# Transposed keys and gated tiles by DMA in two of three blocks, and an output projection that waits per row block

## The chip, the cores and the metric

The kernel runs on the 8 cores of one Trainium2 chip. Each core computes its own sequences and no core waits for another. The metric is the device time of the slowest core in microseconds, and a comparison is between the kernel before and the kernel with the change.

## The reference

One layer of a hybrid encoder. Each core has one new stream of 2048 tokens and four running streams of 64 tokens, width 1024.

```
q, k, v, g, cb, cc, cx, gr, gc = split(x @ w_in)           # 11264 columns
q, k = rotary(q), rotary(k) / 16                           # 4 heads of 256, values of 512
per chunk of 64 tokens and head:
  o = (q k^T * intra) v + (q S) * inter
  S = S * carry + (k * upd)^T v
r = (silu(g) * o / rms(o)) @ w_ret_out
c = (cb * conv3(cc * cx)) @ w_conv_out
m = sigmoid(gr) * r + sigmoid(gc) * c
h = LayerNorm(alpha * x + m @ w_o)
y = LayerNorm(alpha * h + (silu(h w_up_a) * (h w_up_b)) @ w_down)
```

## The kernel before

The 2304 tokens of a core are worked in three blocks s = 0, 1, 2 of 768 tokens, that is, six tiles t of 128 tokens, and two chunks of three tiles. In blocks 1 and 2 tile 0 holds running streams (kind 1). Keys and queries are computed with channels on the partitions (kT, qT), values and gates with tokens on the partitions.

One list, `steps()`, is the order of work for every engine. Each of TensorE, ScalarE, VectorE, GpSimd and SyncE (SP) walks through the same list and issues what it has to do at each step, after the semaphore waits that this step needs. A queue is in order, so an instruction that waits holds all that comes later on that engine. `Plan` walks through the list too and hands out the eight PSUM banks in turn (`take` and `give`) and the twelve places for weight blocks, which GpSimd's queue loads ahead.

A block goes through these stages:
- **Retention**, per head h and tile t: G (gate projection), KT (the tile's keys turned so that tokens are on the partitions), S (scores), O (the output: scores times values, plus queries times the carried state in bf16, Sbf), U (the update of the state by keys and values), `gated` (VectorE's product of O, its norm and the gate), OT (the gated tile turned so that channels are on the partitions). Between them TensorE computes the next head's K, Q and V, or the first convolution steps in head 3. VectorE rotates K and Q (`rope`).
- **Convolution** (CV), **merge** (M: GR, GC, R, CO; VectorE writes row block c of mT), **output projection** OUT(t, half) with LayerNorm (`lnb`) and the turned result HT, then the MLP (UP, DN, `fin`).

What the change touches:
- KT: TensorE transposes both halves of the tile's keys into a bank (line 769), ScalarE scales them by the decay into kp (line 926), and U reads kp (line 813). kp has two places, by t.
- OT: tiles in `BYDMA` = (1, 2, 3, 4) are written by `gated` into one of eight slots of ogd (line 1131) and turned by a DMA transpose from SP (line 1330) into goT, which R reads. Tiles 0 and 5 are transposed by TensorE (line 802) and copied by ScalarE (line 950). The slots lie over the LayerNorm parameters, which are loaded after the last transposes of a block.
- OUT waits for row block 7 of mT, the last, of its chunk, and then does eight matmuls, one per row block (line 856). It stands close behind the merge of the second chunk, written out by hand in `steps()`:

```
yield from [gr6, gc6, O(0, 0), O(0, 1), r6, L(0), co6, O(1, 0), gr7, O(1, 1), L(1), gc7, O(2, 0), T(0), O(2, 1), r7, co7, L(2),
            O(3, 0), T(1), O(3, 1), O(4, 0), L(3), O(4, 1), T(2), ("next", s), L(4), O(5, 0), e0[0], O(5, 1), ...
```

Of the kernel before, what the change touches and what calls it, by code (L numbers as in the profile page):

```python
# [9 lines left out]
BF16 = mybir.dt.bfloat16  # L10
# [7 lines left out]
H = 4  # L18
# [139 lines left out]
BYDMA = (1, 2, 3, 4)  # L158
# [3 lines left out]
def og_slot(h, t):  # L162

    return (4 * h + BYDMA.index(t)) % 8

# [138 lines left out]
class Plan:  # L304
# [72 lines left out]
    def visit(self, st):  # L377
# [21 lines left out]
        elif k in ("KT", "S", "HT") or k == "OT" and a[2] not in BYDMA:  # L399
# [106 lines left out]
def build_program(cdec):  # L506
# [43 lines left out]
    with es:  # L550
# [29 lines left out]
        STAT = sbuf("stat", 1024)  # L580
        P = [es.enter_context(nc.psum_tensor(f"P{i}", [128, 512], F32)) for i in range(8)]
# [8 lines left out]
        kp = View(KP, 0, 2, 256, BF16)  # L590
        mT = View(MT, 0, 8, TS, BF16)
# [43 lines left out]
        squared = signal("squared")  # L635
        state_cast = signal("state_cast")
# [28 lines left out]
        turned = [landing(f"turned{i}") for i in range(8)]  # L665
        y_out = [landing(f"y{t}") for t in range(NT)]
# [32 lines left out]
        def turned_by(s, h, t):  # L699

            if t in BYDMA:
                return turned[og_slot(h, t)].ev((s, h, t))
            return taken(("OT", s, h, t))

# [10 lines left out]
        def tensor_program(pe):  # L715
# [10 lines left out]
            for st in order:  # L726
# [36 lines left out]
                elif k == "KT":  # L763
# [33 lines left out]
                elif k == "OT" and st[3] not in BYDMA:  # L797
# [6 lines left out]
                elif k == "U":  # L804
                    _, s, h, t = st
                    pe.wait_ge(*taken(("KT", s, h, t)))
# [41 lines left out]
                elif k == "OUT":  # L848
                    _, s, t, nh = st
                    pe.wait_ge(*merged.ev((s, 7, chunk(t))))  # L850
                    ps = bank(st)
                    for kh in range(2):
                        pe.wait_ge(*loaded(s, ("O", nh, kh)))
                        wk = wv(s, ("O", nh, kh), 4)
                        for i in range(4):
                            mm = pe.do.matmul(ps[:, :], mT(4 * kh + i, t * 128, t * 128 + 128), wk(i), start=(kh == 0 and i == 0), stop=(kh == 1 and i == 3))  # L856
# [35 lines left out]
        def scalar_program(act):  # L892
# [9 lines left out]
            for st in order:  # L902
# [12 lines left out]
                elif k == "G":  # L915
# [5 lines left out]
                    act.do.activation(out=gg(t % 3), in_=P[plan.bank[st]][:, :], func=AF.Silu).then_inc(free[plan.bank[st]], 1)  # L921
                elif k == "KT":
# [21 lines left out]
                elif k == "OT" and st[3] not in BYDMA:  # L944
# [39 lines left out]
        def vector_program(dve):  # L984
# [6 lines left out]
            def rope(s, h, w, ci):  # L991
# [5 lines left out]
                dve.wait_ge(*cs_in[ci].ev(s))  # L997
                dve.wait_ge(*made(g1))
# [79 lines left out]
            for st in order:  # L1078
# [39 lines left out]
                elif k == "gated":  # L1118
# [3 lines left out]
                    if t in BYDMA:  # L1122
                        n = s * H + h - 2
                        if n >= 0:
                            dve.wait_ge(*turned[og_slot(h, t)].ev((n // H, n % H, t)))
# [309 lines left out]
```

## Time and profile before

| | |
|---|---|
| three timed runs, us | 1599.43, 1608.16, 1796.48 (median 1608.16) |
| profiled execution, us | 1597.17 |
| its span on the slowest core, us | 1595.9 (the cores: 1592.4 to 1595.9) |
| TensorE busy | 1565.0 us, 98% |
| VectorE, ScalarE, GpSimd busy | 52%, 27%, 16% |
| mean granted TensorE clock | 0.997 to 0.999 of full speed, by core |

Busy shares say how much of the span an engine worked, not whether it was waited for. The chain that ended last says that, and the list of waits says where. The profile's line numbers are those of the kernel before.

### The profile page before, as it was taken

What the parts mean: (1) busy time and instruction counts of PE and PEld (TensorE: products, weight loads), DVE (VectorE), ACT (ScalarE), POOL (GpSimd) and SP (SyncE); (2) the same over time, 40 slices, a digit from 0 to 9 for tenths busy, and PEclk for the clock granted to TensorE, in tenths of its full rate; (3) what the DMA queues carried; (4) which work ended last, traced back from release to release, by engine and by line L of the source; (5) the groups of instructions that cost most, each with busy time, mean ns of one, the idle gap of its engine ahead of it and who ended that gap; (6) DMA issues with size and microseconds to landing.
All of it is one profiled execution on the core that took longest, in us unless ns stands there. A gap on an engine that the chain in (4) does not pass through costs nothing.

```text
span 1595.9 us, 26991 instructions; the slowest of 8 cores (1592.4 to 1595.9 us)
## 1 busy us (share of the span) xinstructions
PE 1565.0 (98%) x9118; PEld 865.7 (54%) x9118; DVE 823.6 (52%) x1528; ACT 429.1 (27%) x857; POOL 253.8 (16%) x468
## 2 busy tenths in 40 slices
PE   5999999999999999999999999999999999999997
PEld 2555566655664455556665566444555566556654
DVE  2566672256222866668324732276666842473226
ACT  1555511112110055552111211005555221121100
POOL 1122211011011222221101210022222110111101
PEclk9999999999999999999999999999999999999999
DMA  9998999999999784337323643257545542235311
GB/s 187 190 187 191 170 238 226 220 241 215 205 221 239 174 271 144 121 116 214 106 67 117 177 146 103 53 132 246 159 133 132 177 135 92 94 118 159 106 41 79
DMA packets 100308, 253.05 MB, mean 159 GB/s; under 512 B 34384, under 2 KB 36048, under 8 KB 100176
## 3 DMA queue, kind: packets, MB, share of 16 engines
q0 software_dynamic: 40752, 149.70, 41.6%
q1 hardware_dynamic: 58848, 100.58, 20.9%
q8 instruction: 78, 1.28, 0.3%
q10 hardware_dynamic: 576, 1.05, 0.2%
q14 instruction: 54, 0.44, 0.1%
HBM read 237.88 MB, written 65.58 MB: 190 GB/s over the span
## 4 chain that ended last, share of the span: by engine, by line
PE 95%; DMA 3%; DVE 1%; issue 1%; POOL 0%; DVEq 0%; ACTq 0%; POOLq 0%; SPq 0%
PE P L873 22%; PE P L761 15%; PE P L822 12%; PE P L845 12%; PE P L882 9%; PE P L834 8%; PE P L740 7%; PE P L856 4%; PE P L813 2%; PE P L795 2%; DMA sb_W<-wb 1%; PE P L785 1%; DMA sb_cst<-cs 1%; DMA sb_RA<-wb 1%; PE P L769 1%
## 5 line engine op out<-in xcount | busy, mean ns | idle before, releaser
L873 PE MATMUL P<-sb_R,sb_W 128*128 128x384 bf16 x2112 | 345.7, 326 | 0.0
L873 PEld LDWEIGHTS P<-sb_R,sb_W 128*128 128x128 bf16 x2112 | 206.3, 98 | 136.0 <-issue 0.6
L761 PE MATMUL P<-sb_W,sb_xT 128*128 128x512 bf16 x1104 | 255.0, 379 | 0.0
L822 PE MATMUL P<-sb_xT,sb_W 128*128 128x384 bf16 x1152 | 196.0, 326 | 0.0
L761 PEld LDWEIGHTS P<-sb_W,sb_xT 128*128 128x128 bf16 x1104 | 106.7, 98 | 125.3 <-issue 2.8
L1246 POOL DMA_DIRECT2D sb_W<-w x174 | 95.7, 551 | 455.2 <-PE P L873 190.3
L740 PE MATMUL P<-sb_xT,sb_W 128*128 128x384 bf16 x768 | 144.3, 334 | 15.4 <-ACT sb_xT L909 14.2
L1151 DVE TENSOR_TENSOR sb_scr<-P,sb_scr 128x384 f32<-128x384 f32 x96 | 53.5, 557 | 197.2 <-PE P L834 165.6
L822 PEld LDWEIGHTS P<-sb_xT,sb_W 128*128 128x128 bf16 x1152 | 111.6, 98 | 74.9 <-issue 0.8
L982 ACT ACTIVATE sb_scr<-P 128x384 f32<-128x384 f32 x132 | 64.8, 491 | 265.1 <-PE P L873 265.0
L845 PE MATMUL P<-sb_xT,sb_W 128*128 128x384 bf16 x768 | 133.1, 326 | 0.0
L834 PE MATMUL P<-sb_RA,sb_W 128*128 128x384 bf16 x768 | 132.6, 326 | 0.0
L974 ACT ACTIVATE sb_scr<-P 128x384 f32<-128x384 f32 x96 | 46.8, 491 | 268.0 <-DVE sb_mT L1155 210.4
L740 PEld LDWEIGHTS P<-sb_xT,sb_W 128*128 128x128 bf16 x768 | 73.6, 99 | 67.1 <-issue 23.5
L1246 POOL DMA_DIRECT2D sb_W<-wb x104 | 57.0, 555 | 323.2 <-DMA w<-sb_W 160.4
L1093 DVE TENSOR_TENSOR sb_sTm<-P,sb_maskt 128x128 bf16<-128x128 f32 x72 | 20.9, 290 | 163.0 <-PE P L777 163.0
L845 PEld LDWEIGHTS P<-sb_xT,sb_W 128*128 128x128 bf16 x768 | 75.2, 98 | 50.3
L834 PEld LDWEIGHTS P<-sb_RA,sb_W 128*128 128x128 bf16 x768 | 75.1, 98 | 50.3
L914 ACT ACTIVATE sb_hset<-P 128x512 bf16<-128x512 f32 x72 | 42.9, 596 | 204.2 <-PE P L761 179.4
L957 ACT ACTIVATE sb_Sbf<-sb_St 128x512 bf16<-128x512 f32 x104 | 63.7, 630 | 76.9 <-DVE sb_St L1116 70.9
L1185 DVE TENSOR_TENSOR sb_mT<-P,sb_scr 128x384 bf16<-128x384 f32 x48 | 26.8, 557 | 98.0 <-PE P L873 98.0
L1116 DVE SCALAR_TENSOR_TENSOR sb_St<-sb_St,P 128x512 f32<-128x512 f32 x120 | 77.0, 683 | 0.2 <-issue 0.2
(102 smaller groups left out, 1765.3 us busy)
## 6 DMA issues: line engine op xcount, KB each, us to landing
sb_W<-w POOLq DMA_DIRECT2D x174, 512.0 KB, 5.2
sb_W<-wb POOLq DMA_DIRECT2D x104, 512.0 KB, 16.5
w<-sb_W SPq DMA_DIRECT2D x87, 512.0 KB, 27.2
sb_xres<-xp SPq DMA_DIRECT2D x16, 512.0 KB, 11.1
sb_xres<-sret SPq DMA_DIRECT2D x16, 512.0 KB, 6.9
ss_o<-sb_xres SPq DMA_DIRECT2D x16, 512.0 KB, 3.8
yp<-sb_RA SPq DMA_DIRECT2D x15, 512.0 KB, 4.9
sb_lnp<-lnp SPq DMA_DIRECT2D x12, 512.0 KB, 7.0
```

The source lines that it names most:

```text
L740: mm = pe.do.matmul(ps[:, 0:CW], wk(kc, hf * 128, hf * 128 + 128), xT[ci](kc), start=(kc == 0), stop=(kc == 7))
L761: mm = pe.do.matmul(ps[:, :], xT[chunk(t)](4 * kh + i, *xcols(t)), wk(i), start=(kh == 0 and i == 0), stop=(kh == 1 and i == 3))
L822: mm = pe.do.matmul(ps[:, 0:CW], wk(kc, c % 2 * 128, c % 2 * 128 + 128), xT[ci](kc), start=(kc == 0), stop=(kc == 7))
L834: mm = pe.do.matmul(ps[:, 0:CW], wk(i, c % 2 * 128, c % 2 * 128 + 128), goT[ci](8 * kh + i), start=(kh == 0 and i == 0), stop=(kh == 1 and ...
L845: mm = pe.do.matmul(ps[:, 0:CW], wk(kc, c % 2 * 128, c % 2 * 128 + 128), cvT(kc, ci * CW, ci * CW + CW) if name == "CO" else xT[ci](kc), s ...
L856: mm = pe.do.matmul(ps[:, :], mT(4 * kh + i, t * 128, t * 128 + 128), wk(i), start=(kh == 0 and i == 0), stop=(kh == 1 and i == 3))
L873: mm = pe.do.matmul(ps[:, 0:CW], wk(kc, j % 2 * 128, j % 2 * 128 + 128), hT(kc, ci * CW, ci * CW + CW), start=(kc == 0), stop=(kc == 7))
L882: mm = pe.do.matmul(ps[:, :], zT[j](0, t * 128, t * 128 + 128), wv(s, key, 4)(row), start=(i == 0), stop=(i == NJ - 1))
L957: act.do.activation(out=Sbf(a + hf), in_=St(2 * h + hf), func=AF.Copy).then_inc(*state_cast.up((s, h, t + 1)))
L982: act.do.activation(out=into_scratch(st), in_=P[plan.bank[st]][:, 0:CW], func=AF.Silu).then_inc(free[plan.bank[st]], 1)
L1116: dve.do.scalar_tensor_tensor(out=St(a), in0=St(a), scalar=float(cdec[0, h]), in1=P[plan.bank[g]][:, :], op0=ALU.mult, op1=ALU.add).then_i ...
L1246: pool.do.dma_start(out=View(WR, place * 4096, 1, 2048, BF16)(0), in_=source[BLK[key]]).then_inc(*w_in[place].up((s, key)))
```

## The change

Three parts.
1. **Keys.** In blocks 1 and 2 KT is no TensorE step any more and takes no bank. After the rotation of a chunk of keys SP issues two DMA transposes, one for each half of the head's channels, that write three tiles into a new buffer kd. That is four DMA transposes a head. SP first waits until ScalarE has read the last tile of that chunk for the head before (`keyed`), as kd holds one head. ScalarE scales from kd into kp, after the landing of both halves and after the U of two tiles before, and U waits for `keyed`.
2. **Gated tiles.** In blocks 1 and 2 all six tiles of a head go through ogd and a DMA transpose. The eight slots are handed out by a running count (`TURNS`), and `gated` waits for the landing of the transpose eight tiles earlier.
3. **OUT** waits before each of its matmuls for that matmul's row block of mT, and no longer at its start for the last.


```
-BYDMA = (1, 2, 3, 4)
+def by_dma(s):
+    return (1, 2, 3, 4) if s == 0 else tuple(range(NT))
 NEARLY = 6
...
-def og_slot(h, t):
-    return (4 * h + BYDMA.index(t)) % 8
+TURNS = [(s, h, t) for s in range(NST) for h in range(H) for t in by_dma(s)]
+def og_slot(s, h, t):
+    return TURNS.index((s, h, t)) % 8
+def og_before(s, h, t):
+    i = TURNS.index((s, h, t)) - 8
+    return TURNS[i] if i >= 0 else None
...
             return [(a[0], (k, a[1], 0)), (a[0], (k, a[1], 1))]
-        elif k in ("KT", "S", "HT") or k == "OT" and a[2] not in BYDMA:
+        elif k == "KT" and a[0] > 0:
+            pass
+        elif k in ("KT", "S", "HT") or k == "OT" and a[2] not in by_dma(a[0]):
             self.take(st)
...
         STAT = sbuf("stat", 1024)
+        KD = sbuf("kd", NT * 512)
         P = [es.enter_context(nc.psum_tensor(f"P{i}", [128, 512], F32)) for i in range(8)]
...
         kp = View(KP, 0, 2, 256, BF16)
+        kd = View(KD, 0, 2 * NT, 128, BF16)
+        kd_half = [kd.full.rearrange("p (t two) b -> p two t b", two=2)[:, hf] for hf in range(2)]
         mT = View(MT, 0, 8, TS, BF16)
...
         squared = signal("squared")
+        keyed = signal("keyed")
         state_cast = signal("state_cast")
...
         turned = [landing(f"turned{i}") for i in range(8)]
+        k_turned = [[landing(f"k_turned{ci}{hf}") for hf in range(2)] for ci in range(2)]
         y_out = [landing(f"y{t}") for t in range(NT)]
...
-            if t in BYDMA:
-                return turned[og_slot(h, t)].ev((s, h, t))
+            if t in by_dma(s):
+                return turned[og_slot(s, h, t)].ev((s, h, t))
             return taken(("OT", s, h, t))
+        def keys_ready(s, h, t):
+            return keyed.ev((s, h, t)) if s > 0 else taken(("KT", s, h, t))
+        def two_tiles_before(s, h, t):
+            n = (s * H + h) * NT + t - 2
+            return n // (H * NT), n // NT % H, n % NT
...
                     mm.then_inc(full[plan.bank[st]], 1)
-                elif k == "KT":
+                elif k == "KT" and st[1] == 0:
                     _, s, h, t = st
...
                     mm.then_inc(full[plan.bank[st]], 1)
-                elif k == "OT" and st[3] not in BYDMA:
+                elif k == "OT" and st[3] not in by_dma(st[1]):
                     _, s, h, t = st
...
                     _, s, h, t = st
-                    pe.wait_ge(*taken(("KT", s, h, t)))
+                    pe.wait_ge(*keys_ready(s, h, t))
                     pe.wait_ge(*taken(("V", s, h, t)))
...
                     _, s, t, nh = st
-                    pe.wait_ge(*merged.ev((s, 7, chunk(t))))
                     ps = bank(st)
...
                         for i in range(4):
+                            pe.wait_ge(*merged.ev((s, 4 * kh + i, chunk(t))))
                             mm = pe.do.matmul(ps[:, :], mT(4 * kh + i, t * 128, t * 128 + 128), wk(i), start=(kh == 0 and i == 0), stop=(kh == 1 and i == 3))
...
                     act.do.activation(out=gg(t % 3), in_=P[plan.bank[st]][:, :], func=AF.Silu).then_inc(free[plan.bank[st]], 1)
+                elif k == "KT" and st[1] > 0:
+                    _, s, h, t = st
+                    before = ("U", *two_tiles_before(s, h, t))
+                    for hf in range(2):
+                        act.wait_ge(*k_turned[chunk(t)][hf].ev((s, h)))
+                        for vi in range(1 + kind(before[1], before[3])):
+                            act.wait_ge(*made((*before, hf, vi)))
+                    act.do.activation(out=kp(t % 2), in_=kd.full[:, 2 * t:2 * t + 2, :], func=AF.Identity, scale=vec(kind(s, t), h, h + 1)).then_inc(*keyed.up((s, h, t)))
                 elif k == "KT":
...
                     act.do.activation(out=junk(0), in_=P[plan.bank[st]][:, :], func=AF.Square, accum_out=stat(0, c, c + 1)).then_inc(*squared.up((s, h, t)))
-                elif k == "OT" and st[3] not in BYDMA:
+                elif k == "OT" and st[3] not in by_dma(st[1]):
                     _, s, h, t = st
...
                 dve.wait_ge(*cs_in[ci].ev(s))
+                n = s * H + h - 2
+                if w == "K" and n >= H:
+                    for hf in range(2):
+                        dve.wait_ge(*k_turned[ci][hf].ev((n // H, n % H)))
                 dve.wait_ge(*made(g1))
...
                     c = rs(s, h, t)
-                    if t in BYDMA:
-                        n = s * H + h - 2
-                        if n >= 0:
-                            dve.wait_ge(*turned[og_slot(h, t)].ev((n // H, n % H, t)))
-                        out = ogd(og_slot(h, t))
+                    if t in by_dma(s):
+                        if og_before(s, h, t):
+                            dve.wait_ge(*turned[og_slot(s, h, t)].ev(og_before(s, h, t)))
+                        out = ogd(og_slot(s, h, t))
                     else:
...
                     sp.do.dma_start(out=haloT.flat, in_=halo_d[:, :]).then_inc(*halo_in.up(0))
+                elif k == "rope" and st[1] > 0 and st[3] == "K":
+                    _, s, h, _, ci = st
+                    n = s * H + h - 1
+                    if n >= H:
+                        sp.wait_ge(*keyed.ev((n // H, n % H, 3 * ci + 2)))
+                    sp.wait_ge(*roped.ev((s, h, "K", ci)))
+                    for hf in range(2):
+                        sp.do.dma_start_transpose(out=kd_half[hf][:, 3 * ci:3 * ci + 3], in_=kT[h % 2](hf, ci * CW, ci * CW + CW)).then_inc(*k_turned[ci][hf].up((s, h)))
                 elif k == "ldSs":
...
                     load_cs(st[1], st[2])
-                elif k == "OT" and st[3] in BYDMA:
+                elif k == "OT" and st[3] in by_dma(st[1]):
                     _, s, h, t = st
...
                     sp.wait_ge(*taken(("O", s, h, t)))
-                    sp.do.dma_start_transpose(out=goT[chunk(t)]((4 * h, 4 * h + 4), *xcols(t)), in_=ogd(og_slot(h, t))).then_inc(*turned[og_slot(h, t)].up((s, h, t)))
+                    sp.do.dma_start_transpose(out=goT[chunk(t)]((4 * h, 4 * h + 4), *xcols(t)), in_=ogd(og_slot(s, h, t))).then_inc(*turned[og_slot(s, h, t)].up((s, h, t)))
                 elif k == "U" and kind(st[1], st[3]) == 1:
...
                     if i == 0:
-                        for h in (2, 3):
-                            for t in BYDMA:
-                                sp.wait_ge(*turned[og_slot(h, t)].ev((s, h, t)))
+                        for g in [g for g in TURNS if g[0] == s][-8:]:
+                            sp.wait_ge(*turned[og_slot(*g)].ev(g))
                     else:
```

How this looks in the queues. In the rows P is a PSUM bank, sb_hset keys, queries and values, sb_idb the identity, sb_kd the new buffer and sb_lnp the ogd slots. On TensorE, block 1, head 0, from behind U of tile 0 on, before:

```order
L761 MATMUL P<-sb_W,sb_xT 128x512 x8
L769 MATMUL P<-sb_idb,sb_hset 128x128 x2
L740 MATMUL P<-sb_xT,sb_W 128x384 x8
L785 MATMUL P<-sb_hset,sb_sTm 128x512
L795 MATMUL P<-sb_Sbf,sb_hset 128x512 x2
L802 MATMUL P<-sb_idb,sb_og 128x128 x4
L740 MATMUL P<-sb_xT,sb_W 128x384 x8
L777 MATMUL P<-sb_hset 128x128 x2
L813 MATMUL P<-sb_hset,sb_kp 128x512 x2
L761 MATMUL P<-sb_W,sb_xT 128x512 x8
L769 MATMUL P<-sb_idb,sb_hset 128x128 x2
```

With the change:

```order
L789 MATMUL P<-sb_W,sb_xT 128x512 x8
L768 MATMUL P<-sb_xT,sb_W 128x384 x8
L813 MATMUL P<-sb_hset,sb_sTm 128x512
L823 MATMUL P<-sb_Sbf,sb_hset 128x512 x2
L768 MATMUL P<-sb_xT,sb_W 128x384 x8
L805 MATMUL P<-sb_hset 128x128 x2
L841 MATMUL P<-sb_hset,sb_kp 128x512 x2
L789 MATMUL P<-sb_W,sb_xT 128x512 x8
L768 MATMUL P<-sb_xT,sb_W 128x384 x8
```

The KT pairs and the four OT transposes are gone, all else keeps its order; the line numbers are those of the new file. On TensorE at OUT(3,0) of block 0, with the waits, before:

```order
L834 MATMUL P<-sb_RA,sb_W 128x384 [waits taken_5]
L834 MATMUL P<-sb_RA,sb_W 128x384 x15
L845 MATMUL P<-sb_R,sb_W 128x384 [waits taken_1]
L845 MATMUL P<-sb_R,sb_W 128x384 x7
L856 MATMUL P<-sb_W,sb_mT 128x512 [waits merged,taken_2]
L856 MATMUL P<-sb_W,sb_mT 128x512 x7
L863 MATMUL P<-sb_idb,sb_gg 128x128 [waits h_cast,taken_0]
```

With the change:

```order
L862 MATMUL P<-sb_RA,sb_W 128x384 [waits taken_5]
L862 MATMUL P<-sb_RA,sb_W 128x384 x15
L873 MATMUL P<-sb_R,sb_W 128x384 [waits taken_1]
L873 MATMUL P<-sb_R,sb_W 128x384 x7
L884 MATMUL P<-sb_W,sb_mT 128x512 [waits taken_2]
L884 MATMUL P<-sb_W,sb_mT 128x512 x5
L884 MATMUL P<-sb_W,sb_mT 128x512 [waits merged] x2
L891 MATMUL P<-sb_idb,sb_gg 128x128 [waits h_cast,taken_0]
```

The wait for `merged` moved from the first matmul to the last two. On SP, block 1, head 0, from the load of a state to the last gated tile of the head, before:

```order
L1292 DMA sb_xres<-sret 128x2x512 [waits landed_So00,landed_So01]
L1292 DMA sb_xres<-sret 128x2x512
L1330 DMA_TRANSPOSE sb_RA<-sb_lnp 128x4x128 [waits landed_y0,landed_y1,landed_y2,taken_2]
L1330 DMA_TRANSPOSE sb_RA<-sb_lnp 128x4x128 [waits taken_5]
L1330 DMA_TRANSPOSE sb_RA<-sb_lnp 128x4x128 [waits landed_y3,landed_y4,landed_y5,taken_6]
L1330 DMA_TRANSPOSE sb_RA<-sb_lnp 128x4x128 [waits taken_5]
L1336 DMA ss_o<-sb_xres 128x2x512 [waits taken_6,taken_3]
L1336 DMA ss_o<-sb_xres 128x2x512 [waits taken_2,taken_1]
```

With the change:

```order
L1331 DMA sb_xres<-sret 128x2x512 [waits landed_So00,landed_So01]
L1331 DMA sb_xres<-sret 128x2x512
L1364 DMA_TRANSPOSE sb_kd<-sb_hset 128x3x128 [waits keyed,roped]
L1364 DMA_TRANSPOSE sb_kd<-sb_hset 128x3x128
L1377 DMA_TRANSPOSE sb_RA<-sb_lnp 128x4x128 [waits landed_y0,landed_y1,landed_y2,taken_0]
L1377 DMA_TRANSPOSE sb_RA<-sb_lnp 128x4x128 [waits taken_3]
L1364 DMA_TRANSPOSE sb_kd<-sb_hset 128x3x128 [waits keyed,roped]
L1364 DMA_TRANSPOSE sb_kd<-sb_hset 128x3x128
L1377 DMA_TRANSPOSE sb_RA<-sb_lnp 128x4x128 [waits taken_1]
L1377 DMA_TRANSPOSE sb_RA<-sb_lnp 128x4x128 [waits landed_y3,landed_y4,landed_y5,taken_3]
L1377 DMA_TRANSPOSE sb_RA<-sb_lnp 128x4x128 [waits taken_2]
L1377 DMA_TRANSPOSE sb_RA<-sb_lnp 128x4x128 [waits taken_6]
```

Two key transposes now stand ahead of gated tile 0 and two behind tile 1, each pair behind `keyed` and `roped`, and tiles 0 and 5 have joined the others.

## Rows read from the trace of the kernel before

**Rows 1.** The page: busy engines and the chain that ended last
```profile
PE 1565.0 (98%) x9118; PEld 865.7 (54%) x9118; DVE 823.6 (52%) x1528; ACT 429.1 (27%) x857; POOL 253.8 (16%) x468
...
PE 95%; DMA 3%; DVE 1%; issue 1%; POOL 0%; DVEq 0%; ACTq 0%; POOLq 0%; SPq 0%
```

**Rows 2.** Table by stage: busy us (instructions), clock, DMA share, GB/s
```profile
40.00:206.00 166.00, 166.00 (x954) 87.78 (x953) 104.76 (x206) 84.96 (x177) 34.02 (x73) 1.00 1.02 184
...
562.00:729.00 167.00, 166.98 (x966) 86.58 (x964) 109.63 (x224) 88.77 (x180) 35.32 (x73) 1.00 0.54 166
```

**Rows 3.** The list of what TensorE waited for: total, times, longest
```profile
PE P L856 <- DVE sb_mT L1155: 4.8, 3, 1.6
...
PE P L740 <- DMA sb_W<-wb: 1.2, 2, 0.7
```

**Rows 4.** Instructions on the tile idb: duration min/median/max ns
```profile
L769 PE MATMUL P<-sb_idb,sb_hset x144: 219/219/219, 45.8 to 1237.5; 128*128 128x128 bf16 x144
```

**Rows 5.** Timeline of TensorE, block 1, heads 0 and 1: start, length
```profile
571.45 1.89 PE L761 MATMUL P<-sb_W,sb_xT 128*128 128x512 bf16 x8
573.17 0.28 PE L769 MATMUL P<-sb_idb,sb_hset 128*128 128x128 bf16 x2
573.28 1.46 PE L740 MATMUL P<-sb_xT,sb_W 128*128 128x384 bf16 x8
...
575.23 0.39 PE L802 MATMUL P<-sb_idb,sb_og 128*128 128x128 bf16 x4
575.45 1.46 PE L740 MATMUL P<-sb_xT,sb_W 128*128 128x384 bf16 x8
...
577.29 1.89 PE L761 MATMUL P<-sb_W,sb_xT 128*128 128x512 bf16 x8
...
580.65 0.59 PE L795 MATMUL P<-sb_Sbf,sb_hset 128*128 128x512 bf16 x2
...
611.33 1.89 PE L761 MATMUL P<-sb_W,sb_xT 128*128 128x512 bf16 x8
```

**Rows 6.** Timeline around OUT(3,0) of block 1
```profile
880.22 0.56 DVE L1155 TENSOR_TENSOR sb_mT<-sb_scr 128x384 bf16<-128x384 f32 x1
...
881.03 1.89 PE L856 MATMUL P<-sb_W,sb_mT 128*128 128x512 bf16 x8 [1.58 <-DVE sb_mT L1155]
...
901.69 1.28 DVE L1076 SCALAR_TENSOR_TENSOR sb_gg<-sb_RA,sb_stat,sb_lnp 128x1024 bf16<-128x1024 f32 x1 [0.18 <-DVE sb_RA L1073]
...
904.88 0.61 PE L863 MATMUL P<-sb_idb,sb_gg 128*128 128x128 bf16 x8
```

**Rows 7.** Timeline, loop with the keys' rotation, block 1 head 0
```profile
571.33 2.48 DVE L1103 SCALAR_TENSOR_TENSOR sb_xres<-sb_xres,P 128x512 f32<-128x512 f32 x4
...
575.78 0.55 DVE L1003 TENSOR_TENSOR sb_scr<-P,sb_cst 128x384 f32<-128x384 f32 x1
...
576.94 0.54 DVE L1006 TENSOR_TENSOR sb_hset<-sb_scr 128x384 bf16<-128x384 f32 x1
...
578.38 1.23 ACT L957 ACTIVATE sb_Sbf<-sb_St 128x512 bf16<-128x512 f32 x2 [1.71 <-DVE sb_St L1116]
...
582.76 0.29 DVE L1093 TENSOR_TENSOR sb_sTm<-P,sb_maskt 128x128 bf16<-128x128 f32 x1 [0.23 <-PE P L777]
```

**Rows 8.** Timeline of ScalarE, kp steps, block 1, heads 0 and 1
```profile
593.78 0.47 ACT L926 ACTIVATE sb_kp<-P,sb_vec 128x256 bf16<-128x256 bf16 x1
...
600.97 0.47 ACT L926 ACTIVATE sb_kp<-P,sb_vec 128x256 bf16<-128x256 bf16 x1
...
619.88 0.47 ACT L926 ACTIVATE sb_kp<-P,sb_vec 128x256 bf16<-128x256 bf16 x1
```

**Rows 9.** DMA transposes of line 1330: issue ns, landing us, block 0 then 1
```profile
DMA to landing us min/median/max: 2.4/13.3/35.4
...
L1330 SPq DMA_TRANSPOSE sb_RA<-sb_lnp x16: 1174/1184/1912, 585.2 to 721.1; - x16
...
DMA to landing us min/median/max: 2.4/4.1/7.3
```

## The prediction

> **What bounds the kernel now.** I read the page's busy times first: TensorE is busy for 98% of the span and the chain that ended last is 95% TensorE [rows 1]. So the time is the sum of what TensorE's queue costs, plus its few waits. The table by stage then shows that in the retention stage of block 1 (562 to 729 us) TensorE is busy for 166.98 of 167 us, VectorE for 110 and ScalarE for 89, at a granted clock of 1.00 [rows 2]. Nothing but TensorE work sets the end there, and an instruction taken out of its queue is a gain as long as no new wait appears. The list of TensorE's waits shows the exceptions. Behind the first loads of the program they are the three for mT, 4.8 us in total, one before an output projection in each block, and 1.2 us for weights [rows 3].
>
> **The transposes that leave TensorE.** Per tile of blocks 1 and 2 the key transpose KT is two transposes, 2 x 4 x 6 = 48 tiles. OT is four transposes, and those for t = 0 and t = 5 leave: 2 x 4 x 2 = 16 tiles. That is 96 + 64 = 160 transposes, at a duration of 219 ns each [rows 4]; the 96 of KT are two thirds of the 144 in that row, and block 0 keeps the others. The duration isn't the price, since matmuls overlap. The price is the distance between starts: KT starts at 573.17 and what follows at 573.28, so two transposes cost 0.11 us. OT starts at 575.23 and its successor at 575.45, so four cost 0.22 us [rows 5]. Their weight loads, 98 ns each, cost nothing beyond it: the eight 128x512 matmuls ahead take 573.17 - 571.45 = 1.72 us, or 0.216 each, and the order of starts has no gap at the transposes. Hence 48 x 0.11 = 5.3 us and 16 x 0.22 = 3.5 us, **8.8 us** together.
>
> **The output projection.** Before OUT(3,0) TensorE idles 1.58 us, because it waits for mT's last row block, which VectorE writes from 880.22 to 880.78 [rows 6]. By the new waits it needs rows 0 to 6 first, and those adds stand before the projection's first tiles in VectorE's order, so they are long done. TensorE reached this place at about 881.03 - 1.58 = 879.45, and seven matmuls at 0.216 us fill 1.51 us. The eighth then starts near 880.96, after the data. In the three blocks that is 3 x 1.5 = **4.5 us**. The other OUT steps didn't wait, so their extra waits cost nothing visible. What is late next? VectorE is dense afterwards. The last norm of this stretch ends at 901.69 + 1.28 = 902.97 and TensorE's HT of that tile starts at 904.88, so there is 1.9 us of slack. If TensorE moves by 1.5 us and VectorE not at all, 0.4 us is left. That holds, narrowly. I bound the term by 0 and 3 x 1.58 = 4.7 us and take 4.5.
>
> **What the removal triggers on VectorE and ScalarE.** In the loop with the keys' rotation VectorE runs without a pause from 571.33 to about 582.53, and its next wait for TensorE is only 0.23 us [rows 7]. The removed work between U(0) and S(3) is two KTs and one OT, 0.44 us. So VectorE can fall 0.2 us behind there. TensorE's nearest need for it is the state copy for O(2): ScalarE ends it at 578.38 + 1.23 = 579.61 [rows 7], TensorE uses it at 580.65 [rows 5], which leaves 1.0 us, and 0.6 us after the change. ScalarE keeps its kp step: it now reads SBUF instead of a bank, for some 0.47 us as now [rows 8]. It loses 16 copies of OT. The banks that KT and OT no longer take let each other bank rest longer. I followed the reuse step by step through a head: the tightest new one is G(3) on the bank of the second half of the keys, freed at 575.78 + 0.55 = 576.33, and used by G near 577.29 - 0.33 [rows 5, 7]; 0.6 us is left. All of this costs **nothing**.
>
> **What it adds on SP and the DMA.** SP gets 32 key transposes and 16 more of gated tiles. One takes SP 1.18 us to issue and lands in 4.1 us, at most 7.3, in block 1 [rows 9]. Per head there are ten, 12 us of SP in a head of 40 us. The keys have a deadline. For head 1, chunk 0 is rotated by 576.94 + 0.54 = 577.48 and its first kp is at 600.97: 23.5 us. Chunk 1's two DMAs wait for two things: the rotation, and the last kp of the head before, which frees kd and ends at 593.78 + 0.47 = 594.25. Their first reader is the kp at 619.88: 25.6 us [rows 7, 8]. Two issues and the slowest landing, 2.4 + 7.3, are 9.7 us. That leaves 14 us. Behind that wait SP holds the transposes of the gated tiles 2 and 3, some 9 us late at worst; their slots are needed again eight tiles later, some 50 us, and the merge needs them after the head's convolutions. VectorE's waits for slots and for the keys of two heads before are met long before. For block 1's first head the rotation lies before V(0..5) of that head and SP then also issues the y stores after it: 2.4 us of delay at most, on a queue that nobody waits for at that place.
>
> The other cost is traffic: 32 x 96 KB and 16 x 128 KB are 5.2 MB more of small packets in two stages; in block 1 its DMA share is 0.54. Block 0 did the same stage at a share of 1.02 and TensorE was busy for 166.0 of 166 us [rows 2], so even full DMA engines starve nobody who prefetches like this. I bound the effect by 0 and by 5 us (ten late landings of a weight block at half a microsecond, the 1.2 us over two waits of [rows 3] being the only such waits now) and take 0.
>
> **A page against the change.** On the trace a transpose costs TensorE 0.054 us of start distance [rows 5]. The Trainium skill, page "VectorE: DVE Perf Modes", section "The three transpose paths", gives 390 ns on TensorE against 1309 ns by DMA for a 128x128 tile, and its rules prefer TensorE wherever a PSUM destination is acceptable. By those figures (an estimate from that page) the moved 160 tiles would be 62 us of TensorE time saved against 209 us of DMA work added. No row here has an isolated transpose by DMA; one of four tiles in 4.1 us or less is cheaper than that, and it runs beside TensorE rather than on it.
>
> **The sum.** 5.3 + 3.5 + 4.5 = 13.3 us. The profiled execution took 1597.17 us, so its like after the change takes 1583.9. The three timed runs were 1599.43, 1608.16 and 1796.48, so 2.3 and 11 us above it for the two undisturbed ones. I add 4 us, nearer to the first, and predict **1588**. Against the profiled execution the gain is 0.8%. A difference under 2% counts as no change here.
>
> **Rivals.**
> (A) The output wait only moves to the norm and HT behind it, so the 4.5 us return. For it: the 0.4 us of slack. Against it: VectorE, once TensorE delivers earlier, moves a little too. 1588 + 4.5 = 1592.5. Chance 0.10.
> (B) The keys land late and TensorE stalls at U: slower than before. Block 0's landings had a median of 13.3 us and a maximum of 35.4 with full DMA engines [rows 9]. With 35.4 for each, 2.4 + 35.4 = 37.8 us stands against 23.5 and 25.6, so each of the 12 half heads (2 blocks, 3 heads that are rotated inside the stage, 2 chunks) stalls some 13 us: 159 us, about 1747. The stall begins at a landing of 21 to 23 us. It passes 2% at (32 + 13) / 12 = 3.8 us each, that is, landings of some 26 us. Against it: a DMA share of 0.54 and landings of 7.3 us at the most. Chance 0.03.
> (C) Small new waits (a bank, a state copy, a weight block, the kp chain) eat half or all of the 8.8 us, and perhaps 5 more: 1592 to 1602. Against it: the slacks above. Chance 0.09.
> (D) Each transpose gives back its whole duration of 219 ns [rows 4]: 160 x 0.219 = 35.0 us instead of 8.8, 1588 - 26.2 = 1562, faster by over 2%. Against it: the start distances. Chance 0.02.
> (E) TensorE's stream doesn't change, since the transposes stay. The written-out order excludes it, chance 0.
>
> **Chances and range.** The forecast has 0.75, and it, A and C are all within 2%. Faster by over 2% 0.02, slower 0.04 (B, and 0.01 for a stall that I don't see), within 2% 0.94. The range takes in the state of the machine (the profiled level 1584 less 0.3% of spread is 1579; the upper of the two undisturbed runs is 11 us above, 1595), A on top of it (1599.5) and part of C: 1578 to 1602.
>
> **What the new profile would show.** TensorE: no transposes by idb in the loops of blocks 1 and 2, and the distance from one head to the next down from 39.9 us to about 39.9 - 6 x 0.11 - 2 x 0.22 = 38.8. Before OUT(3,0) the wait goes to under 0.1 us, and HT(5) doesn't wait. SP: ten transposes a head, landing in 3 to 8 us. ScalarE: kp never waits for k_turned. The DMA share of both stages rises to 0.6 to 0.8. I am wrong if TensorE waits at U for kp, at O for Sbf or at HT for h_cast, or if the loops shorten by more than the start distances say.

## The result

| | before | after |
|---|---|---|
| median of 20 executions, us | 1601.18 (1596.51 to 1922.12) | 1590.69 (1582.9 to 1906.67) |
| profiled execution, us | 1597.17 | 1583.77 |
| its span on the slowest core, us | 1595.9 | 1582.5 |

The ratio after to before is **0.993, interval 0.991 to 0.995**. Executions in which a whole die ran at a lower clock count in the medians of the tables and in their highest values, and are left out of the ratios, of the core medians and of every count of compared executions. The change makes the kernel 0.7% faster. The forecast was 1588, range 1578 to 1602, no change of 2%. The two profiled executions differ by 13.4 us, and the sum of the prediction was 13.3.

The page of the kernel after. TensorE is still busy for 98%, and the chain that ended last is still TensorE's [rows 1]:

```profile
PE 1550.3 (98%) x8875; PEld 854.9 (54%) x8958; DVE 822.4 (52%) x1528; ACT 422.0 (27%) x841; POOL 257.5 (16%) x468
...
PE 93%; DMA 4%; DVE 1%; issue 1%; POOL 1%; DVEq 0%; ACTq 0%; POOLq 0%; SPq 0%
```

The matmul count is below the weight loads' 8958 because this core's trace lacks 83 matmul records. So the difference to the 1565.0 us of [rows 1], 15 us, overstates the work that left. On the six cores whose records are complete in both traces TensorE is busy for 1554.5 us on average, against 1563.7 before: 9.2 us less. A head of work is measured by its starts below for the same reason.

The same table by stage as [rows 2], the retention stages of blocks 0, 1 and 2:

```profile
40.00:206.00 166.00, 165.11 (x941) 87.94 (x957) 104.37 (x206) 84.09 (x177) 34.02 (x73) 1.00 0.98 187
562.00:727.00 165.00, 163.78 (x887) 83.61 (x901) 111.57 (x233) 86.07 (x174) 37.61 (x75) 1.00 0.64 180
1077.00:1241.00 164.00, 162.77 (x879) 82.84 (x894) 110.35 (x228) 85.97 (x173) 36.60 (x73) 1.00 0.71 189
```

From its first update U to its last, block 1 took 152.9 us before (570.8 to 723.7) and takes 148.9 now (569.1 to 718.0). The granted clock stays at 1.00, and the DMA share of block 1's stage rises from 0.54 to 0.64. The list of what TensorE waited for, total, times and longest, answers to [rows 3]. The wait for mT is gone. New behind the first loads of the program is the line at L901:

```profile
PE P L768 <- ACT sb_xT L937: 11.5, 3, 8.6
PE P L768 <- DMA sb_xT<-xT: 2.2, 1, 2.2
PE P L768 <- DVE sb_W L1123: 2.2, 1, 2.2
PE P L901 <- DVE sb_RA L1200: 1.6, 1, 1.6
PE P L768 <- DMA sb_W<-wb: 1.1, 2, 0.6
```

The timeline of TensorE at the place of [rows 5]. The eight matmuls of L789 (L761 before) are followed by L768 (L740) with no transpose between:

```profile
569.74 1.89 PE L789 MATMUL P<-sb_W,sb_xT 128*128 128x512 bf16 x8
571.47 1.46 PE L768 MATMUL P<-sb_xT,sb_W 128*128 128x384 bf16 x8
...
608.51 1.24 PE L789 MATMUL P<-sb_W,sb_xT 128*128 128x512 bf16 x5
```

A head now takes 608.51 - 569.74 = 38.77 us. It took 611.33 - 571.45 = 39.88. The difference is 1.11 us, and six KTs and two OTs at the start distances of the prediction are 6 x 0.11 + 2 x 0.22 = 1.10.

The timeline around OUT(3,0) of block 1, the place of [rows 6]:

```profile
873.55 1.80 PE L884 MATMUL P<-sb_W,sb_mT 128*128 128x512 bf16 x7
...
874.27 0.56 DVE L1194 TENSOR_TENSOR sb_mT<-sb_scr 128x384 bf16<-128x384 f32 x1
...
875.22 0.61 PE L891 MATMUL P<-sb_idb,sb_gg 128*128 128x128 bf16 x8
```

OUT now starts 0.7 us *before* the add that writes the last row block. The row shows seven of the eight matmuls, running beside the add, and the transposes that follow start 1.67 us after OUT did, with no idle time noted before them. The norm at the tight spot behind it has room too:

```profile
895.26 1.28 DVE L1116 SCALAR_TENSOR_TENSOR sb_gg<-sb_RA,sb_stat,sb_lnp 128x1024 bf16<-128x1024 f32 x1 [0.18 <-DVE sb_RA L1113]
...
897.40 0.61 PE L891 MATMUL P<-sb_idb,sb_gg 128*128 128x128 bf16 x8
```

It ends at 896.54, so 0.86 us of slack is left where 0.4 was forecast.

SP's DMA transposes, with issue in ns and landing in us. First the keys' (L1364) in block 1's stage, then the gated tiles' (L1377) there, then those of the keys of block 1's first head, which are issued while block 0 still runs its MLP (the answers to [rows 9]):

```profile
L1364 SPq DMA_TRANSPOSE sb_kd<-sb_hset x12: 1178/1215/1427, 584.0 to 670.8; - x12
...
DMA to landing us min/median/max: 2.3/5.1/6.5
...
L1377 SPq DMA_TRANSPOSE sb_RA<-sb_lnp x24: 1188/1212/2104, 587.0 to 721.1; - x24
...
DMA to landing us min/median/max: 2.4/4.3/6.5
...
L1364 SPq DMA_TRANSPOSE sb_kd<-sb_hset x4: 1179/1273/1619, 522.2 to 547.7; - x4
...
DMA to landing us min/median/max: 2.4/11.6/20.9
```

### The profile page after: what moved, and what is told of

Same layout as the page of the kernel before. It is cut to its first block, busy times and chain, and to the rows that moved or that the text cites. A ratio compares the mean times of both kernels' runs of the same rounds, so it can differ in the third digit from the quotient of the medians.

```text
span 1582.5 us, 26769 instructions; the slowest of 8 cores (1579.0 to 1582.5 us)
## 1 busy us (share of the span) xinstructions
PE 1550.3 (98%) x8875; PEld 854.9 (54%) x8958; DVE 822.4 (52%) x1528; ACT 422.0 (27%) x841; POOL 257.5 (16%) x468
## 4 chain that ended last, share of the span: by engine, by line
PE 93%; DMA 4%; DVE 1%; issue 1%; POOL 1%; DVEq 0%; ACTq 0%; POOLq 0%; SPq 0%
PE P L901 21%; PE P L789 15%; PE P L850 12%; PE P L873 12%; PE P L910 9%; PE P L768 8%; PE P L862 8%; PE P L884 3%; PE P L841 2%; PE P L823 2%; DMA sb_xres<-xp 2%; DMA sb_xT<-xT 1%; PE P L813 1%; DMA sb_W<-wb 1%; PE P L778 1%
## 5 line engine op out<-in xcount | busy, mean ns | idle before, releaser
L901 PE MATMUL P<-sb_R,sb_W 128*128 128x384 bf16 x2112 | 346.0, 326 | 1.7 <-DVE sb_RA L1200 1.6
L901 PEld LDWEIGHTS P<-sb_R,sb_W 128*128 128x128 bf16 x2112 | 205.7, 98 | 138.7 <-issue 3.2
L789 PE MATMUL P<-sb_W,sb_xT 128*128 128x512 bf16 x1080 | 251.0, 379 | 1.6
L789 PEld LDWEIGHTS P<-sb_W,sb_xT 128*128 128x128 bf16 x1104 | 107.0, 98 | 128.2 <-issue 2.8
L768 PE MATMUL P<-sb_xT,sb_W 128*128 128x384 bf16 x768 | 143.5, 333 | 16.9 <-ACT sb_xT L937 11.5
L768 PEld LDWEIGHTS P<-sb_xT,sb_W 128*128 128x128 bf16 x768 | 74.3, 99 | 76.8 <-issue 25.7
L1133 DVE TENSOR_TENSOR sb_sTm<-P,sb_maskt 128x128 bf16<-128x128 f32 x72 | 20.9, 290 | 155.7 <-PE P L805 155.7
```

What stands on the lines that cost most here:

```text
L768: mm = pe.do.matmul(ps[:, 0:CW], wk(kc, hf * 128, hf * 128 + 128), xT[ci](kc), start=(kc == 0), stop=(kc == 7))
L789: mm = pe.do.matmul(ps[:, :], xT[chunk(t)](4 * kh + i, *xcols(t)), wk(i), start=(kh == 0 and i == 0), stop=(kh == 1 and i == 3))
L901: mm = pe.do.matmul(ps[:, 0:CW], wk(kc, j % 2 * 128, j % 2 * 128 + 128), hT(kc, ci * CW, ci * CW + CW), start=(kc == 0), stop=(kc == 7))
```

## The experiments

Four kernels each do a part of the change. The medians of whole executions turned out blurred by an effect that the third group of runs explains: in part of the executions one or two cores are 8 to 12 us longer. So beside each ratio I give the median over all cores of all compared executions, which a few late cores don't move. Set against the kernel before on the same chip, it is the sharper measure: the kernel before gave 1594.2, 1593.9 and 1593.9 in its three sets of executions, the changed kernel 1580.8, 1580.6 and 1581.0.

### Each part by itself

**OUT's waits alone**, the rest as before:

```
-                    pe.wait_ge(*merged.ev((s, 7, chunk(t))))
...
+                            pe.wait_ge(*merged.ev((s, 4 * kh + i, chunk(t))))
```

> The kernel before with the per-row-block wait of OUT alone, in all three blocks. Theory (the terms are real and add up, each is work or a wait that leaves TensorE's queue): 3 x 1.5 = 4.5 us less than before, ratio about 0.997, and no TensorE wait before OUT(3,0); the distance between heads of blocks 1 and 2 stays 39.9 us. Rival (the wait only moves behind OUT, to the norm and HT): the span stays within 1 us of before and HT or UP shows a wait of about 1.5 us. Second question, the wide spread of the changed kernel's times (a core at 1588 to 1594 us in many executions): if the earlier OUT causes it, single cores here lie some 10 us above the others too.

**Both kinds of transposes alone**: the changed kernel with OUT's old wait.

```
+                    pe.wait_ge(*merged.ev((s, 7, chunk(t))))
...
-                            pe.wait_ge(*merged.ev((s, 4 * kh + i, chunk(t))))
```

> The changed kernel with OUT's old wait: keys and gated tiles by DMA in blocks 1 and 2. Theory: 5.3 + 3.5 = 8.8 us less than before, ratio about 0.9945, span of a typical core about 1585; TensorE's three waits of 1.58 us before OUT(3,0) are there again. Rival (new small waits eat part of it): 3 to 6 us less. If the added DMA transposes cause the wide spread, single cores here lie some 10 us above the others.

**Keys alone**: as the last one, and gated tiles as before.

```
-    return (1, 2, 3, 4) if s == 0 else tuple(range(NT))
+    return (1, 2, 3, 4)
```

> Only the keys of blocks 1 and 2 by DMA: tiles 1 to 4 of the gated ones by DMA as before, OUT waits as before. Theory: 48 x 0.11 = 5.3 us less than before, a head 0.66 us shorter (39.9 to 39.2). Rival (each transpose gives back its whole duration of 219 ns): 96 x 0.219 = 21 us less. Rival (keys land late): TensorE waits before U.

**Gated tiles alone**: OUT's old wait, and KT stays a TensorE step in all blocks.

```
-        elif k == "KT" and a[0] > 0:
-            pass
...
-                elif k == "KT" and st[1] == 0:
+                elif k == "KT":
```

> Only the gated tiles 0 and 5 of blocks 1 and 2 by DMA, keys and OUT as before. Theory: 16 x 0.22 = 3.5 us less than before, a head 0.44 us shorter. Rival (whole duration): 64 x 0.219 = 14 us less.

Then the whole change again, on another chip, beside the runs of the next part:

> The changed kernel again, beside the next three on the same chip. Theory (two levels: the undisturbed level 13 us under the undisturbed level of before, and executions in which one core stalls in block 0's retention, because a DMA transpose issued or landed late there; this code is that of before): undisturbed cores at 1578 to 1583 us, and cores at 1588 to 1596 us with one wait of TensorE before 135 us into the span, the same in before some 13 us higher. Rival (the changed kernel's own stages 1 and 2 cause the second level): a long wait of TensorE behind 560 us in a slow core.

| kernel | median, us | ratio and interval | core median, us | less than before | term of the sum |
|---|---|---|---|---|---|
| before (same chip) | 1600.33 | | 1594.2 | | |
| OUT's waits | 1602.85 | 0.999, 0.996 to 1.001 | 1589.3 | 4.9 | 4.5 |
| keys | 1600.0 | 0.998, 0.995 to 1.001 | 1588.8 | 5.4 | 5.3 |
| gated tiles | 1593.82 | 0.996, 0.994 to 0.998 | 1590.3 | 3.9 | 3.5 |
| both transposes | 1598.05 | 0.998, 0.995 to 1.000 | 1585.2 | 9.0 | 8.8 |
| the whole change, again | 1594.18 | 0.994, 0.992 to 0.997 | 1580.6 | 13.3 | 13.3 |

(The last row stands against its own kernel before, core median 1593.9.) Every term came out within half a microsecond. The keys and the gated tiles (9.3) add up to the pair (9.0), and the pair and OUT's waits (13.9) to the whole (13.3), within 0.6 us. The traces show the same without any median. OUT's wait for mT is absent from all cores of out_only and stands again in the other three kernels, with 4.8 us in total on the slowest core of transposes_only. The start distance from head 0 to head 1 of block 1 is 39.89 us with OUT's waits alone, as in the kernel before. It is 39.22 with the keys alone and 39.44 with the gated tiles alone, and 38.77 with both, as in the changed kernel. That wait, then the two starts of keys_only and the two of gated_only, on core 0 of each:

```profile
PE P L884 <- DVE sb_mT L1194: 4.8, 3, 1.7
...
568.69 1.89 PE L789 MATMUL P<-sb_W,sb_xT 128*128 128x512 bf16 x8
...
607.91 1.89 PE L789 MATMUL P<-sb_W,sb_xT 128*128 128x512 bf16 x8
...
569.05 1.89 PE L787 MATMUL P<-sb_W,sb_xT 128*128 128x512 bf16 x8
...
608.49 1.89 PE L787 MATMUL P<-sb_W,sb_xT 128*128 128x512 bf16 x8
```

Rival A, the gain of OUT returned behind it, would have left out_only at no difference. Rival D would have made the keys alone 96 x 0.219 = 21 us. Both fall. The ratios say less: the intervals of OUT's waits, of the keys and of both transposes all reach 1, because the late cores hide 5 us and more.

### What a transpose costs in block 0

Block 0 has its DMA transposes in both kernels, while the DMA engines are full. If a TensorE transpose costs 0.054 us, taking all 16 of its gated tiles back to TensorE must cost 16 x 0.22 = 3.5 us.

```
-    return (1, 2, 3, 4) if s == 0 else tuple(range(NT))
+    return () if s == 0 else tuple(range(NT))
```

> The changed kernel, with all six gated tiles of block 0 transposed by TensorE (none by DMA there; blocks 1 and 2 as changed). Theory (the second level comes from block 0's DMA transposes): it costs 16 tiles x 0.22 = 3.5 us in the undisturbed level, so about 1583.8 + 3.5 = 1587.3, and the second level is gone, all executions within about 3 us of each other; median some 2 to 4 us under the changed kernel's. Rival (it comes from blocks 1 and 2, or from saturated DMA engines in general): still cores some 10 us above the others.

And half of them, `(1, 3)` in that line:

> The changed kernel, with two gated tiles a head of block 0 (1 and 3) by DMA in place of four. Costs 8 x 0.22 = 1.8 us in the undisturbed level: 1585.6. A slot is used again after four heads and not two. Theory: the second level is rare or gone, since a transpose has twice the time to land; median 1586 to 1588. Rival as in the run before.

| kernel | median, us | range of the compared | ratio and interval | core median, us |
|---|---|---|---|---|
| changed, same chip | 1594.18 | 1582.2 to 1596.4 | 0.994, 0.992 to 0.997 | 1580.6 |
| no DMA transposes in block 0 | 1587.33 | 1586.0 to 1587.7 | 0.992, 0.990 to 0.995 | 1584.0 |
| two tiles a head in block 0 | 1586.88 | 1584.7 to 1592.0 | 0.992, 0.989 to 0.994 | 1582.3 |

The core medians are 3.4 and 1.7 us above the changed kernel's. That is 3.4 / 64 = 0.053 us a transpose, the start distance again. But the five compared *executions* with no DMA transposes in block 0 all lie within 1.7 us of each other, while 18 of the changed kernel's 33 (its three sets together) lie over 6 us above the lowest of their set. Five are few. If late executions came as often here, none in five would have a chance of 2%; at the rate of the kernel before, 22 of 70, it would be 15%. Of the six with two tiles a head one is late, and its late core (1590.7 us) waits 5.2 us for weight blocks in block 0's MLP. Whether the executions are shorter isn't settled: the medians of the compared ones are 1587.1 and 1586.9 against 1589.9 over the 33, and the intervals of the ratios overlap. What the runs show is that block 0's DMA transposes buy 3.4 us on every core, and they point to late cores as the price.

### Where the late cores come from

The trace of out_only has such a core, core 5, with a span of 1602.8 us beside 1586.5 to 1592.4 for the others. Its excess over the core median of 1589.3 is 13.5 us. Of that, 10.1 are one wait of TensorE in block 0's retention, in code that the change doesn't touch, and 2.5 more are lost right behind it (see the last section). The timelines of SP, GpSimd, VectorE and TensorE of this core, followed from the cause to the effect (line numbers of the kernel before):

```profile
98.94 15.44 SPq L1330 DMA_TRANSPOSE sb_RA<-sb_lnp  x1
114.47 5.79 SPq L1306 DMA_DIRECT2D w<-sb_W  x2
...
122.20 0.62 POOL L1246 DMA_DIRECT2D sb_W<-wb  x1 [20.97 <-DMA w<-sb_W]
122.87 0.27 POOL L1270 TENSOR_SCALAR sb_stat<-sb_stat,sb_vec 128x1 f32<-128x1 f32 x1
123.28 0.56 POOL L1273 TENSOR_TENSOR sb_stat<-sb_stat,sb_ucar 128x1 f32<-128x1 f32 x1
...
123.96 0.75 DVE L1131 SCALAR_TENSOR_TENSOR sb_lnp<-P,sb_stat,sb_gg 128x512 bf16<-128x512 f32 x1 [13.42 <-POOL sb_stat L1273]
...
124.86 0.59 PE L813 MATMUL P<-sb_hset,sb_kp 128*128 128x512 bf16 x1 [10.08 <-DVE sb_lnp L1131]
```

SP is held for 15.44 us by the issue of one DMA transpose, where 1.18 is the least. Behind it in SP's order stands the store of a weight block to DRAM (L1306, `w<-sb_W`). GpSimd may load the next weight block only when that store has left the place, and waits 20.97 us (L1246). The tile's norm statistics stand behind that load in GpSimd's order (L1270, L1273). VectorE's `gated` needs them, and TensorE needs the bank that `gated` frees and the update behind it. No step of this is TensorE's or VectorE's fault, and a list of TensorE's waits alone names VectorE.

In the repeat of the changed kernel cores 1 and 6 show the same chain. Core 6, its SP, GpSimd and TensorE:

```profile
101.12 16.35 SPq L1377 DMA_TRANSPOSE sb_RA<-sb_lnp  x1
...
122.72 0.62 POOL L1285 DMA_DIRECT2D sb_W<-wb  x1 [18.70 <-DMA w<-sb_W]
...
125.38 0.58 PE L841 MATMUL P<-sb_hset,sb_kp 128*128 128x512 bf16 x1 [7.81 <-DVE sb_lnp L1170]
```

Keys_only's core 3 and transposes_only's core 4 show it too, with SP held for 15.95 and 15.40 us and TensorE waiting 9.3 and 6.1. In the profile of the changed kernel, where no core is late, SP is held as well, for 10.44 and 11.42 us by two transposes before 97 us, but not by the next one, and the same GpSimd wait is short:

```profile
97.45 1.82 SPq L1377 DMA_TRANSPOSE sb_RA<-sb_lnp  x1
...
105.61 0.62 POOL L1285 DMA_DIRECT2D sb_W<-wb  x1 [5.94 <-DMA w<-sb_W]
```

Not every late core shows the chain. Core 5 of transposes_only (1599.3 us) pauses 4.19 us within a G step at 105.84, and the profile names no releaser. Core 1 of keys_only (1595.1) has no wait of TensorE for any engine or load behind 60 us except those for mT; its TensorE did 5 us less work than core 0's in the first 40 us.

If the chain is right, it can be cut at the store: GpSimd issues the 24 weight stores itself, and SP keeps the transposes.

```
+                for key in plan.first_used.get(st, []):          # in GpSimd's program
+                    place = plan.slot[0, key]
+                    pool.wait_ge(*loaded(0, key))
+                    pool.do.dma_start(out=w16_d[BLK[key]], in_=View(WR, place * 4096, 1, 2048, BF16)(0)).then_inc(*w16_out[place].up(key))
...
-                for key in plan.first_used.get(st, []):          # in SP's program
```

> The changed kernel, but the 24 stores that write block 0's weight blocks to DRAM for the later blocks are issued by GpSimd instead of SP; block 0 keeps its 16 DMA transposes on SP. Theory: the second level comes from SP. In the disturbed cores a DMA transpose holds SP for 15 to 16 us near 98 to 118 us, the next weight store stands behind it, GpSimd waits 15 to 20 us for that store before it may load the next weight block, and the norm's statistics of the next tile stand behind the load in GpSimd's order. With the store on GpSimd itself that chain is cut: GpSimd waits under 6 us for a store, no TensorE wait of 4 us or more between 80 and 135 us, undisturbed level as in the changed kernel (1582 to 1586, core median 1580.6 within 1.5 us) and no run above 1589. Rival 1: the DMA engines are full and everything is late, whoever issues: 4 in 10 runs or more stay at 1590 to 1597. Rival 2: GpSimd now waits for its own loads and stores in its order and holds the statistics back in every run: new waits of TensorE in all cores, 1590 to 1605.

The changed kernel once more beside it:

> The changed kernel once more, beside stores_pool on the same chip, to count how often the second level shows. From the runs so far: core median 13 us under the kernel before (some 1581), undisturbed level 1582 to 1586, and a third to two thirds of the runs at 1588 to 1597.

Measured: 1619.48 us (1616.3 to 1620.2), ratio 1.012, 1.010 to 1.015, core median 1605.5; the changed kernel beside it 1591.07, ratio 0.993, 0.990 to 0.996, core median 1581.0, two of five executions above 1590. The expectation failed. None of the eight cores has a wait of TensorE between 80 and 135 us, as it said. But most cores of the other kernels have none there either, and in six of these eight the same wait now stands just ahead, at 75 to 78 us, for 2.1 to 4.7 us. There GpSimd waits 11.9 to 14.5 us for a store that it has issued itself (on core 1 at 48.27 us), so a store is late without SP's hold too. The level of 1582 to 1586 was missed by some 35 us, more than rival 2 had said (1590 to 1605). Core 1, GpSimd and TensorE, in the retention; then core 3, GpSimd and TensorE, in block 0's MLP:

```profile
74.26 0.62 POOL L1285 DMA_DIRECT2D sb_W<-wb  x1 [14.50 <-DMA w<-sb_W]
...
77.96 0.59 PE L841 MATMUL P<-sb_hset,sb_kp 128*128 128x512 bf16 x1 [4.65 <-DVE sb_lnp L1170]
...
483.46 0.53 POOL L1285 DMA_DIRECT2D sb_W<-wb  x1 [8.76 <-DMA w<-sb_W]
484.72 0.53 POOL L1285 DMA_DIRECT2D sb_W<-wb  x1 [0.73 <-DMA w<-sb_W]
485.25 1.06 POOL L1300 DMA_DIRECT2D w<-sb_W  x2
494.82 0.53 POOL L1285 DMA_DIRECT2D sb_W<-wb  x1 [8.51 <-DMA w<-sb_W]
...
489.56 1.02 PE L910 MATMUL P<-sb_W,sb_ub 128*128 128x512 bf16 x4 [3.91 <-DMA sb_W<-wb]
501.62 1.87 PE L910 MATMUL P<-sb_W,sb_mT 128*128 128x512 bf16 x4 [6.95 <-DMA sb_W<-wb]
```

Now a store stands behind a load that waits for an older store, and loads and stores go in turns with TensorE waiting for the loads. So the cut is no remedy, and it doesn't prove that SP's hold is what delays the store; the order of the rows above makes it likely. What the trace of block0_pe shows is that the stores are in time without DMA transposes: on none of its eight cores does GpSimd wait for a store between 80 and 140 us.

### The keys by DMA in block 0 as well

Rival B said what keys by DMA cost when transposes land late. Block 0 is where they do. This kernel drops the condition `s > 0`, so all three blocks turn keys and all gated tiles by DMA. (ScalarE also waits in block 0 for its own square of the tile before.)

```
-                elif k == "rope" and st[1] > 0 and st[3] == "K":
+                elif k == "rope" and st[3] == "K":
...
-            return keyed.ev((s, h, t)) if s > 0 else taken(("KT", s, h, t))
+            return keyed.ev((s, h, t))
```

> The change in block 0 as well: keys by DMA there (24 tiles of KT leave TensorE, 2.6 us) and all six gated tiles (8 tiles, 1.8 us). ScalarE's step on O waits in addition for its own step of the tile before. Theory (late landings cost where the DMA engines are full, and the keys have only some 25 us): landings of 13 to 36 us and issues of up to 15 us on SP make TensorE wait before U and ScalarE before kp in block 0, and the time is longer than the changed kernel's by 20 to 150 us. Rival (the prefetch distance hides it there too): 4.4 us less than the changed kernel, 1579.

Measured: 1616.81 us, ratio 1.010, 1.007 to 1.013, core median 1606.8. So 26 us are lost against the changed kernel, near the low end of what was expected. SP, ScalarE and TensorE of its slowest core:

```profile
36.24 17.33 SPq L1368 DMA_TRANSPOSE sb_kd<-sb_hset  x2
...
62.30 0.51 ACT L958 ACTIVATE sb_kp<-sb_kd,sb_vec 128x256 bf16<-128x256 bf16 x1 [18.50 <-DMA sb_kd<-sb_hset]
...
63.06 1.01 PE L841 MATMUL P<-sb_hset,sb_kp 128*128 128x512 bf16 x2 [14.70 <-ACT sb_kp L958]
```

The stall is B's, at the place that B named, but once and not per half head: 14.5 to 16.4 us by core, at the first head, whose second half of keys is turned just ahead of its use. The other heads' keys landed within 15.5 us on this core, inside the 23 us of the prediction; only the first head's took up to 38.3. The rest of the 26 us is smaller: the lower clock behind the stall (0.62 of full speed from 63 to 70 us) and waits of 0.5 to 8 us that differ by core, for weight blocks and for VectorE. B's price of 13 us for every half head was far too high.

## Why the prediction was right, and where it was off

- **What bounds the kernel.** TensorE's queue did; 9.2 us of its work and 4.8 us of waits left, 1.6 us of a new wait came, and the end came 13.4 us earlier.
- **The transposes.** The price is the distance of starts, 0.054 us, not the 219 ns of a row. The head distance gives 1.11 us against 1.10, the two single kernels 5.4 and 3.9 against 5.3 and 3.5, and block 0's way back 0.053 each. The Trainium skill, page "VectorE: DVE Perf Modes", section "Rules for kernel authors", prefers TensorE wherever a PSUM destination will do. In blocks 1 and 2, where TensorE is the bound and the DMA engines have room, the runs decide against it. In block 0 the keys side with it (26 us lost by DMA); for the gated tiles the core medians don't (3.4 us gained by DMA), and the late cores may.
- **The output projection.** 4.9 us against 4.5. The slack behind it held (0.86 us against 0.4). One wait did appear behind an OUT step, the 1.6 us at L901 in block 0, for VectorE's `RA`; VectorE itself waited there for a late load of x rows: `[2.72 <-DMA sb_xres<-xp]` stands in its row at 364.32. It isn't tied to one part of the change: out_only has it on two cores (2.1 and 0.5 us) and gated_only, with OUT's old wait, on one (1.4). No core of the kernel before has it, and none of block0_pe. I take it for block 0's full DMA engines, which is not shown.
- **ScalarE, VectorE, banks.** No new wait in the loops of blocks 1 and 2, and none of ScalarE for the keys' landing in the whole trace, on any core: the nothing that was forecast.
- **SP and the DMA.** Issue 1.2 us as taken; share 0.64 and 0.71 within the forecast 0.6 to 0.8. The step "lands in 4.1 us, at most 7.3" failed for the keys of a block's first head: 20.9 us in block 1, since these transposes go out in the stage before, where other traffic is heavy, and I had priced them by rows of the retention stage. It cost nothing, as that head's keys are issued early.
- **The level of the executions.** This is the term that was mis-sized. I added 4 us to the profiled time; the median of the changed kernel lies 6.9 above it. The cause is the late cores; the chain of SP and GpSimd above stands in five of the seven traced ones that this document names, and what starts it isn't settled by a run. The step that missed them was "even full DMA engines starve nobody who prefetches like this": the trace of [rows 2] was of an execution in which no core was late. I had noted the upper of two undisturbed runs, 11 us above the profiled one, as spread and hadn't asked what it was. 1588 came 2.7 us too low, and the range held.

What stays open: whether the change makes late cores more frequent. Counted as executions over 6 us above the lowest of their set, before has 22 of 70 and the changed kernel 18 of 33. The keys alone have 6 of 11 and both transposes 7 of 11, but the gated tiles alone none of 10 and OUT's waits alone 4 of 9. So kernels that turn keys by DMA have 31 of 55 and those that don't 26 of 89. That split was made after seeing the counts, the code of block 0's retention is the same in all of them, and I have no mechanism. If it is real, it explains why the ratio (10.9 us) gives less than the core medians (13.3 us).

## What to carry to other kernels

In a stream that TensorE bounds, price an instruction by the distance of starts around it, and check a term of a few microseconds on the median over cores, not on the slowest core's time. Replace one wait for a whole operand by a wait per piece when the consumer reads it in pieces; it is free and hid the last add here. Before work goes to a DMA queue, look at what stands behind it in that queue and how full the engines are at that time: the keys' DMA transposes gain in blocks 1 and 2 and lose 26 us in block 0, and a store that another engine needs stands behind block 0's gated ones.

## What the hardware showed

The clock fell during and after the long stall. The table of stretches of core 5 of out_only, before, during and after the wait, then a normal one (columns as in [rows 2]), and two rows of its TensorE:

```profile
110.10:114.70 4.60, 4.60 (x29) 2.48 (x27) 0.44 (x1) 2.79 (x6) 0.00 (x0) 1.00 0.39 31
114.80:124.80 10.00, 0.00 (x0) 0.00 (x0) 0.84 (x2) 0.00 (x0) 2.40 (x5) 0.76 0.81 210
125.00:131.00 6.00, 6.00 (x17) 2.22 (x17) 4.74 (x9) 1.86 (x3) 1.44 (x3) 0.56 1.21 152
131.00:140.00 9.00, 9.00 (x54) 4.63 (x53) 2.16 (x4) 4.27 (x9) 1.96 (x4) 1.00 1.01 180
...
125.23 6.09 PE L761 MATMUL P<-sb_W,sb_xT 128*128 128x512 bf16 x16
...
131.16 0.28 PE L769 MATMUL P<-sb_idb,sb_hset 128*128 128x128 bf16 x2
```

After 10 us without a matmul the granted clock is 0.56 on average for some 6 us, most of it at the 1.2 GHz level, and is back at 1.00 from 131 us on. The 16 matmuls of L761 take 131.16 - 125.23 = 5.9 us instead of 16 x 0.216 = 3.5. So a stall of 10.1 us costs an estimated 2.5 us more afterwards.

The issue of a DMA transpose isn't a fixed cost of its queue. SP took 1.18 us for one where the DMA engines had room (share 0.64), and up to 16.35 us where they were full. It landed after 2.3 to 6.5 us with room and after up to 35.4 us in block 0 [rows 9]. So the same operation can pay in one stage and not in another.
